# Norm openings with four weight units in four PSUM banks, splits ahead of the row, and first loads in pairs

**Trace summary.** The page is one execution under the profiler, slowest core; times in us unless marked ns, Lnnn a source line. Parts: engine busy times, 40 slices in busy tenths (PEclk is TensorE's granted clock), DMA queues, the critical chain, the costliest instruction groups (busy, mean ns, idle before and its releaser), DMA issues.

```text
span 2149.0 us, 28009 instructions
## 1 busy us (share of the span) xinstructions
PE 2028.1 (94%) x9868; PEld 1684.2 (78%) x9868; DVE 1305.4 (61%) x1906; ACT 748.2 (35%) x1141; POOL 326.3 (15%) x245
## 2 busy tenths in 40 slices
PE   6987897999999799999998999999989999999997
PEld 5866675888888588888887788888767777888886
DVE  5499735333333667777774574765657746647475
ACT  3245343232333332222222342432435533424242
POOL 2565223010111200000001110100100011001002
PEclk9999998999999899999999999999999999999999
DMA  4222241322333011111111233332321022323332
GB/s 170 89 64 69 67 139 45 103 88 98 101 95 98 20 54 45 39 39 39 39 39 40 79 98 98 98 108 88 99 78 40 30 88 79 108 88 98 98 98 79
DMA packets 45864, 168.19 MB, mean 78 GB/s; under 512 B 5217, under 2 KB 5345, under 8 KB 45665
## 3 DMA queue, kind: packets, MB, share of 16 engines
q1 hardware_dynamic: 45648, 165.12, 24.2%
q10 hardware_dynamic: 144, 2.10, 0.3%
HBM read 165.10 MB, written 2.10 MB: 78 GB/s over the span
## 4 chain that ended last, share of the span: by engine, by line
PE 76%; DVE 5%; issue 3%; ACT 2%; POOL 1%; DVEq 0%; POOLq 0%; ACTq 0%
PE ps L248 16%; PE ps L250 16%; PE ps L249 16%; PE ps L260 5%; PE ps L262 5%; PE ps L261 5%; PE ps L548 2%; PE ps L534 2%; PE ps L546 2%; PE ps L1002 1%; PE ps L1027 1%; DVE w_lo L228 1%; PE ps L501 1%; PE ps L1013 1%; PE ps L357 1%
## 5 line engine op out<-in xcount | busy, mean ns | idle before, releaser
L228 DVE TENSOR_TENSOR w_lo<-w_raw,w_hi 128x1024 fp32r<-128x1024 f32 x304 | 419.9, 1381 | 189.5 <-ACT w_hi L223 189.2
L248 PE MATMUL ps<-A_hi,w_hi 128*128 128x512 f32 x1044 | 413.4, 396 | 25.5 <-DVE scr L804 21.7
L249 PE MATMUL ps<-A_lo,w_hi 128*128 128x512 f32 x1044 | 411.0, 394 | 0.0
L250 PE MATMUL ps<-A_hi,w_lo 128*128 128x512 f32 x1044 | 410.6, 393 | 0.0
L223 ACT ACTIVATE w_hi<-w_raw 128x1024 fp32r<-128x1024 f32 x304 | 317.3, 1048 | 201.3 <-PE ps L250 166.7
L248 PE MATMUL ps<-B_hi,w_hi 128*128 128x512 f32 x756 | 296.8, 393 | 7.5 <-DVE scr L804 4.1
L250 PE MATMUL ps<-B_hi,w_lo 128*128 128x512 f32 x756 | 295.6, 391 | 0.0
L249 PE MATMUL ps<-B_lo,w_hi 128*128 128x512 f32 x756 | 295.3, 391 | 0.0
L248 PEld LDWEIGHTS ps<-A_hi,w_hi 128*128 128x128 f32 x1044 | 199.0, 191 | 70.8 <-issue 22.8
L250 PEld LDWEIGHTS ps<-A_hi,w_lo 128*128 128x128 f32 x1044 | 198.9, 191 | 42.3
L249 PEld LDWEIGHTS ps<-A_lo,w_hi 128*128 128x128 f32 x1044 | 199.4, 191 | 41.4
(11 more groups left out here) (263 smaller groups left out, 2836.3 us busy)
## 6 DMA issues: line engine op xcount, KB each, us to landing
w_raw<-d_ws SPq DMA_DIRECT2D x304, 512.0 KB, 3.5
X<-d_xT SPq DMA_DIRECT2D x4, 512.0 KB, 7.5
X<-d_xT ACTq DMA_DIRECT2D x1, 2048.0 KB, 7.9
d_out<-X SPq DMA_DIRECT2D x4, 512.0 KB, 2.7
cst<-d_cst SPq DMA_DIRECT2D x1, 800.0 KB, 10.6
par<-d_par SPq DMA_DIRECT2D x1, 344.5 KB, 3.1
scr<-d_pw SPq DMA_DIRECT2D x1, 256.0 KB, 12.0
small<-d_tail SPq DMA_DIRECT2D x1, 64.0 KB, 11.8
```

The source lines that it names most:

```text
L228: nc.vector.tensor_tensor(w_lo[:, c], raw[:, c], w_hi[:, c].bitcast(F32), ALU.subtract)\
L248: pe.matmul(ps[bank][:], w_hi[:, c], hi, start=k == 0, stop=False)
L249: pe.matmul(ps[bank][:], w_hi[:, c], lo, start=False, stop=False)
L250: last = pe.matmul(ps[bank][:], w_lo[:, c], hi, start=False, stop=k == n - 1)
```

**Old kernel.**

| | before |
|---|---|
| time, median of 3 runs | 2157.93 us (2151.81 to 2162.7) |
| span of the profiled execution | 2149.0 us |
| TensorE matmul busy | 2028.1 us (94%) |
| VectorE busy | 1305.4 us (61%) |
| ScalarE busy | 748.2 us (35%) |
| GpSimd busy | 326.3 us (15%) |
| mean granted TensorE clock | 0.972 |

**Reference program.**

```python
def rmsnorm(x, g):
    xf = x.astype(jnp.float32)
    y = xf * lax.rsqrt(jnp.mean(xf * xf, axis=-1, keepdims=True) + EPS)
    return (y * g.astype(jnp.float32)).astype(x.dtype)
...
        h = rmsnorm(x, norm_mix_pre[l])
        proj = h @ w_in[l]
...
        h = rmsnorm(x, norm_mlp_pre[l])
        f = jnp.square(jax.nn.relu(h @ w_up[l])) @ w_down[l]
...
    u = causal_dwconv(h @ w_up, conv_w) + conv_b
```

**Modification.** Every opening runs four units in four PSUM banks (0, 1 and two that are idle there) before any of them is evacuated; the evacuations of those units read from the bank that `open_bank` gives, and the next units 0 and 1 wait for the evacuation of their own bank (`unit_after_opening`). The order of units, tiles, sums and spread is a function of its own for each kind of opening: `open_loaded` (n0), `open_by_tile` (n1), `open_late` (nf0, kv, n_f1), and code in `second_block_pe` for na, where the products with the narrow `tail` weights move in among the tiles. The two splits that the opening needs (slots 2 and 3) come ahead of the wait for the row on ScalarE and VectorE. The sums of both halves of the squares go into one group of columns, so the mean is one VectorE instruction and not two. At the start of the program each pair of input tiles is followed by a weight unit, and the split of the pooling weights moves behind the first GLU round. The first Q unit of the attention also waits with `unit_after_opening`.

```diff
         def norm_act(act, tag, g, pair, xready, splits=False):
             for m in range(KT):
-                if splits and m in (1, 3):
+                if splits and m % 2:
                     split_hi(act, 0, m // 2)
...
-        def two_units(pe, r, pair, wait, late, n=KT, norm=None):
-            if norm in ("n0", "n1", "na"):
-                unit_wait(pe, r, 0)
-                for k in range(n - late):
-                    part_blocks(pe, 0, 0, pair, k, k + 1, n, wait)
-                    if k == 1:
-                        unit_wait(pe, r, 1)
-                    if k:
-                        part_blocks(pe, 1, 1, pair, k - 1, k, n)
-                part_blocks(pe, 1, 1, pair, n - late - 1, n - late, n)
-            else:
-                for s in range(2):
-                    unit_wait(pe, r, s)
-                    part_blocks(pe, s, s, pair, 0, n - late, n, wait)
-            part_blocks(pe, 0, 0, pair, n - late, n, n, wait).then_inc(S("unit_done0"), 1)
-            if norm:
-                token_sums(pe, norm, KT, 2)
-            part_blocks(pe, 1, 1, pair, n - late, n, n, wait).then_inc(S("unit_done1"), 1)
-            if norm == "n0":
-                pe.wait_ge(S("cst_in"), count("cst_in", 16))
-            if norm:
-                pe.wait_ge(S(norm + "_rt"), count(norm + "_rt", 1))
-                spread(pe, tok[:, NCH:2 * NCH], 3).then_inc(S(norm + "_row"), 1)
+        def two_units(pe, r, pair, wait, late, n=KT):
+            for s in range(2):
+                unit_wait(pe, r, s)
+                part_blocks(pe, s, s, pair, 0, n - late, n, wait)
+            for s in range(2):
+                part_blocks(pe, s, s, pair, n - late, n, n, wait).then_inc(S(f"unit_done{s}"), 1)
+        def open_bank(s, spare):
+            return s if s < 2 else spare + s - 2
+        def open_segment(pe, r, s, pair, first, end, wait, spare):
+            if first == 0:
+                pe.wait_ge(S(f"w_hi{s}"), count(f"w_hi{s}", r + 1))
+                pe.wait_ge(S(f"w_lo{s}"), count(f"w_lo{s}", r + 1))
+                if s < 2:
+                    pe.wait_ge(S(f"evac{s + 2}"), count(f"evac{s + 2}", r))
+            last = part_blocks(pe, open_bank(s, spare), s, pair, first, end, KT, wait)
+            if end == KT:
+                last.then_inc(S(f"unit_done{s}"), 1)
+        def open_row(pe, tag):
+            pe.wait_ge(S(tag + "_rt"), count(tag + "_rt", 1))
+            spread(pe, tok[:, NCH:2 * NCH], 3).then_inc(S(tag + "_row"), 1)
+        def open_loaded(pe, r, pair, tag, spare):
+            wait = pair_wait(tag)(pe)
+            for q in range(4):
+                for s in range(q):
+                    open_segment(pe, r, s, pair, 2 * q, 2 * q + 2, wait, spare)
+                if q < 3:
+                    open_segment(pe, r, q, pair, 0, 2 * q + 2, wait, spare)
+            token_sums(pe, tag, KT, 2)
+            open_segment(pe, r, 3, pair, 0, KT - 2, wait, spare)
+            pe.wait_ge(S("cst_in"), count("cst_in", 16))
+            open_row(pe, tag)
+            open_segment(pe, r, 3, pair, KT - 2, KT, wait, spare)
+        def open_by_tile(pe, r, pair, tag, spare):
+            wait = pair_wait(tag)(pe)
+            for k in range(KT - 2):
+                for s in range(SLOTS):
+                    open_segment(pe, r, s, pair, k, k + 1, wait, spare)
+            for s in range(2):
+                open_segment(pe, r, s, pair, KT - 2, KT, wait, spare)
+                if s == 0:
+                    token_sums(pe, tag, KT, 2)
+            open_segment(pe, r, 2, pair, KT - 2, KT, wait, spare)
+            open_row(pe, tag)
+            open_segment(pe, r, 3, pair, KT - 2, KT, wait, spare)
+        def open_late(pe, r, pair, tag, spare, late=2):
+            wait = pair_wait(tag)(pe)
+            for s in range(SLOTS):
+                if s == 2:
+                    sums_early(pe, tag, KT, 2)
+                elif s == 3:
+                    sums_last(pe, tag, KT, 2)
+                open_segment(pe, r, s, pair, 0, KT - late, wait, spare)
+            for s in range(SLOTS):
+                open_segment(pe, r, s, pair, KT - late, KT, wait, spare)
+                if s == 0:
+                    open_row(pe, tag)
+        def unit_after_opening(pe, r, s, pair):
+            pe.wait_ge(S(f"w_hi{s}"), count(f"w_hi{s}", r + 1))
+            pe.wait_ge(S(f"w_lo{s}"), count(f"w_lo{s}", r + 1))
+            pe.wait_ge(S(f"evac{s}"), count(f"evac{s}", r))
+            blocks(pe, s % 2, s, pair, 0, KT).then_inc(S(f"unit_done{s}"), 1)
...
+        def sums_early(pe, tag, n, bank):
+            pe.wait_ge(S(tag + "_ss"), count(tag + "_ss", n - 2))
+            for c in range(NCH):
+                pe.matmul(ps[bank][:, c:c + 1], SS[:, c * P:(c + 1) * P], ones[:, 0:1], start=c == 0, stop=False)
+        def sums_last(pe, tag, n, bank):
+            pe.wait_ge(S(tag + "_sq"), count(tag + "_sq", n))
+            last_sq = tile(SQ, (n - 1) % 2)
+            for c in range(NCH):
+                last = pe.matmul(ps[bank][:, c:c + 1], last_sq[:, c * P:(c + 1) * P], ones[:, 0:1],
+                                 start=False, stop=c == NCH - 1)
+            last.then_inc(S(tag + "_sum"), 1)
         def token_sums(pe, tag, n, bank):
-            for what, wait_for, last_of in ((SS[:], "_ss", n - 2), (tile(SQ, (n - 1) % 2), "_sq", n)):
-                pe.wait_ge(S(tag + wait_for), count(tag + wait_for, last_of))
-                for c in range(NCH):
-                    col = c + (NCH if wait_for == "_sq" else 0)
-                    last = pe.matmul(ps[bank][:, col:col + 1], what[:, c * P:(c + 1) * P], ones[:, 0:1],
-                                     start=True, stop=True)
-            last.then_inc(S(tag + "_sum"), 1)
+            sums_early(pe, tag, n, bank)
+            sums_last(pe, tag, n, bank)
         def token_mean(dve, tag, bank, n):
             dve.wait_ge(S(tag + "_sum"), count(tag + "_sum", 1))
-            nc.vector.tensor_scalar(tok[:, 24:28], ps[bank][:, 0:NCH], 1.0 / n, EPS, ALU.mult, ALU.add)\
-                .then_inc(S("tok_part"), 1)
-            dve.wait_ge(S("tok_part"), TOK_PART[tag])
-            nc.vector.scalar_tensor_tensor(out=tok[:, 0:NCH], in0=ps[bank][:, NCH:2 * NCH], scalar=1.0 / n,
-                                           in1=tok[:, 24:28], op0=ALU.mult, op1=ALU.add)\
+            nc.vector.tensor_scalar(tok[:, 0:NCH], ps[bank][:, 0:NCH], 1.0 / n, EPS, ALU.mult, ALU.add)\
                 .then_inc(S(tag + "_ms"), 1)
         def token_rsqrt(pool, tag):
...
             for up, down, first, n in ffn_bases(base):
                 def one_round(i, begin):
                     if begin:
-                        two_units(pe, rnd(up, i), inpair, pair_wait(ntag)(pe), 1, norm=ntag)
-                    for s in range(2 if begin else 0, SLOTS):
+                        open_late(pe, rnd(up, i), inpair, ntag, 4)
+                        for s in range(SLOTS):
+                            (unit_after_opening if s < 2 else unit)(pe, rnd(up, 1), s, inpair)
+                        return
+                    for s in range(SLOTS):
                         unit(pe, rnd(up, i), s, inpair)
-                hidden_rounds(pe, up, first, n, one_round)
+                hidden_rounds(pe, up, first, n, one_round, opened=2)
...
                 def one_round(i, begin):
                     for k in range(SLOTS):
                         r = rnd(up, i)
-                        ahead(act, split_hi, r, k)
                         if begin and k == 0:
+                            for ahead_k in range(2):
+                                ahead(act, split_hi, r, ahead_k)
                             norm_row(act, ntag)
                             act.wait_ge(S(t + "_half"), count(t + "_half", 2))
+                        if not begin or k > 1:
+                            ahead(act, split_hi, r, k)
                         q, side = first + 2 * i + k // 2, k % 2
                         act.wait_ge(S(f"evac{k}"), count(f"evac{k}", r + 1))
                         if not begin or k > 1:
...
             dve.wait_ge(S(t + "_half"), count(t + "_half", 2))
             for u in FU:
                 v.memset(u[:, 0:FPAD], 0.0).then_inc(S(t + "_pad"), 1)
+            for k in range(2):
+                ahead(dve, split_lo, rnd(base, 0), k)
             token_mean(dve, ntag, 2, D)
             for up, down, first, n in ffn_bases(base):
                 def one_round(i, begin):
...
                             dve.wait_ge(S(ntag + "_R"), count(ntag + "_R", 1))
                             dve.wait_ge(S(t + "_pad"), count(t + "_pad", 2))
                         q, side = first + 2 * i + k // 2, k % 2
-                        evacuate(dve, r, k, FU[side][:, FPAD:FPAD + T], 1.0, R[:])
-                        ahead(dve, split_lo, r, k)
+                        evacuate(dve, r, k, FU[side][:, FPAD:FPAD + T], 1.0, R[:],
+                                 bank=open_bank(k, 4) if begin else k % 2)
```

(127 more changed lines are left out.)

23 lines of the change are left out of this document (10 added, 13 removed).

**Forecast.** The prediction took TensorE, busy 94% of the span, as the bound. Idle time at six openings summed to 31.6 us; with 2 us taken off, the likeliest gain was 30 us: 2157.9 to 2128 us, range 2113 to 2146.

**Outcome.** The edit hardly moved the run time (+0.41%).

The changed kernel takes 2167.02 us (median of 9 runs, 2162.35 to 2171.17) against 2157.52 us for the kernel before (median of 9): the ratio is 1.0041, with a 95% interval of 1.0024 to 1.0058. It is slower by 0.41%. The forecast was 2128 us.

The account below looks back on a forecast made before the run.

Parts of the forecast that it names:

- No multiplication goes away, so an opening's idle time is the gain: All six openings: each priced as its stretch minus its matmuls' time at the warm pace, 0.222 us each; sum 31.6 us.
- a row that comes later against four finished units: Openings: VectorE must catch up with four evacuations behind the later row; part of 2 us taken off the gain.
- two other terms: Two more weight splits ahead of each row, and later input tiles at the start; in the same 2 us deduction.
- a gain of 1.7, 1.6 and 4.2 us for the last three openings: Last three openings: 15 matmuls in 5.00 us, 20 in 6.00 and 20 in 8.60; the idle time comes back.
- The second opening, 12.2 us: n1: 89 matmuls in 32.00 us, 12.2 us lost; four units on each tile fill the gaps that two leave.
- The third opening, counted at 6 us of 14.0: na: 108 matmuls in 38.00 us, 14.0 us lost; counted as 6 because VectorE has convolution steps after the row.
- The first opening, 5.9 us: First opening: 23 matmuls in 11.00 us, 5.9 us lost at a granted clock of 0.53, counted as gain.
- Two more splits ahead of each row: ScalarE and VectorE: two more weight splits before each row count against the gain, within the 2 us taken off.
- The slower rival: Every opening: splits and fuller queue delay the row, VectorE returns bank waits, some 3 us each; about 2170 us; slower: chance 0.04.

**Why the forecast of 2128 us was wrong.**

The forecast was a gain of 30 us; the kernel lost 9.5. Times of a stage here are read from one trace each, as the start of the same weight split after minus before.

**Main cause.** The change puts the work of units three and four ahead of the norm's row, and with it delays the row by 2.8 to 7.8 us in its stage. Everything that ScalarE and VectorE do with the finished units starts at the row, so the chain from the row to the next unit's weights (10.9 us in a feed-forward opening: copy, two evacuations with their taps, product, split) starts later too, and TensorE, which before had these two units, 48 matmuls, to cover it, has 4.1 us left. In the first feed-forward opening it stands 6.87 us behind the fourth unit and restarts at a granted clock of 0.50, a matmul every 0.43 us instead of 0.227, for the next 5.6 us. With only the order put back in the two feed-forward openings and the attention's, row behind two units and units three and four behind the row in their own banks, the kernel took 2145.5 us, 0.9932 of the kernel before, where the changed kernel is at 1.0041: the row's place in these three openings alone is worth some 1.1%. The chain behind the row stayed 10.9 us long; only its start moved.

**"No multiplication goes away, so an opening's idle time is the gain."** This step failed. The prices were right as sizes of holes: with four units ahead of the row, TensorE no longer waits in front of it. But the matmuls that fill the hole were taken from behind the row, where they covered a second, longer stretch of the other engines' work. The forecast did name "a row that comes later against four finished units", and took 2 us off for it together with two other terms, without a row of the profile to size it. The forecast booked a gain of 1.7, 1.6 and 4.2 us for the last three openings; they measured losses of 6.0, 5.3 and 3.5 us.

**The second opening, 12.2 us.** The filling of the gaps between tiles worked (118 matmuls in a stretch that held 89), and the size was right, but 1.6 us arrived. The fifth unit's weights were split behind two evacuations on ScalarE and VectorE, and TensorE waited 6.21 us for them, then ran 14 matmuls 0.43 us apart. With those splits moved ahead of the evacuations, and the row still 1.8 us late, the stage gained 11.1 us: here the order of the splits was enough. With the row put behind two units instead, the 6.21 us went too, but so did the filling of the gaps, and the stage gained 2.0 us.

**The third opening, counted at 6 us of 14.0 because VectorE has work behind the row.** The doubt was right and too small. That work, not TensorE's, sets when the first head starts; it begins at the row, and the row came 6.0 us later in its stage, behind the narrow products among the tiles and a whole third unit. The stage lost 4.5 us; with the row behind two units, and the narrow products behind the row, it lost 0.4. None of the 6 us arrived even so: a later wait of 6.3 to 6.7 us, 3.77 before, is not explained.

**The first opening, 5.9 us.** 0.8 us arrived, which is not clear of the differences between traces. The row came 7.8 us later, and a wait of 3.62 us for a split stood behind the four units. Moving the split turned it into a wait of 3.35 us for the evacuation, which needs the row; moving the row took the wait away and gained 1.5 us, in a trace that lost 2 us to slow matmuls ahead of the row. What bounds this opening was not isolated.

**"Two more splits ahead of each row", part of the same 2 us.** In the last three openings they cost nothing that shows: with the splits left there and only the row's place undone, all three stages are faster than before. In the second one they do: in the chain of waits of the kernel after, the two splits come right ahead of the power and the spread for the preceding norm's row. That spread starts 2.1 us earlier than before (321.43 against 323.56) in a trace that was 3.8 us ahead, so 1.7 us were lost there. About half of that is the first split, which stands ahead of the mean on VectorE; the other half is the power on GpSimd, which takes 1.93 us beside the second split and took 1.02 us before, with VectorE idle.

```profile
316.99 1.05 ACT w_hi L221
318.06 1.23 DVE w_lo L226
319.44 1.94 POOL tok L406
321.43 2.09 PE ps L412 x8
```

**The slower rival** of the forecast was a row delayed by the splits and the fuller queue ahead of it, handed on by VectorE as waits of some 3 us in each of six openings: 2170 us, with a small chance. It named the direction and the late row, and came within 3 us of the measured 2167, in part by luck: six times 3 us on 2157.9 is 2176, and what brings that to 2170 is not said. What made the rows late was TensorE's order for the most part; the splits show in one place, the 1.7 us above. Four stages lost 3.5 to 6.0 us and two lost nothing. The number that it gives for VectorE, 61% busy over the span, does not decide: the work behind the row is one chain, and VectorE stands idle ahead of the row (6.97 us in the first feed-forward opening) and has that whole chain behind it.

The six stages of the changed kernel add to +16.9 us and the rest of the trace to -0.4. That rest is a -3.0 before the second opening and a +2.6 ahead of the first feed-forward layer, and in both most of it is the granted clock, which differed between the two traces. In the first, the kernel before ran 28 matmuls in 5.99 us at 0.76 where the changed one ran them in 4.64 us at 1.00, and behind the next wait 72 matmuls in 18.3 us at 0.92 instead of 17.0 at 1.00. In the second, the changed kernel ran eight spread matmuls in 2.08 us instead of 1.30 and five more matmuls at the slow pace.

**What to carry to other kernels.**

Before work is moved into a wait, ask what that work covers now: filling one hole with matmuls from behind it opens a hole there, if the other engines' work behind the signal is longer than what TensorE has left (here 10.9 us against 4.1). Where that work is long, put the producer of the signal (here the sums and the spread of the row) as early as its inputs allow, and the filling behind it: in its own banks the filling does not wait for an evacuation before it starts. Where it is short, filling ahead of the signal can pay even so: the second opening gained 11.1 us with its row still late, once the next splits stood first. No run had both, the filled second opening and the early row in the others. Where a weight buffer has as many slots as the opening uses, look at where the refill of the first slot stands in the other engines' programs.

**What the runs showed of the hardware.**

How long TensorE runs slow after a wait differs between traces of the same work. Ahead of the first feed-forward layer both kernels wait 3.06 us for the same operand; then the kernel before runs 8 matmuls at the slow pace (0.43 us each instead of 0.227) and the kernel after 13. The 7.00 us from that restart in the kernel before (TensorE's busy time and matmuls stand behind the length, the granted clock third from the end):

```profile
1162.60:1169.60 7.00, 6.91 (x24) 5.53 (x25) 4.02 (x5) 2.64 (x4) 0.00 (x0) 0.76 0.21 76
```

and in the kernel after:

```profile
1163.20:1170.20 7.00, 6.91 (x19) 5.41 (x20) 4.02 (x5) 2.64 (x4) 0.00 (x0) 0.59 0.27 76
```

That is five matmuls, some 1.1 us, for nothing that the program does. The clock can also be low in one trace and full in another behind nearly the same wait (0.62 and 0.59 us), as in the stretch before the second opening (the same 28 matmuls, before and after):

```profile
234.50:240.50 6.00, 5.99 (x28) 5.11 (x29) 2.17 (x5) 0.00 (x0) 1.93 (x1) 0.76 0.40 133
233.66:238.30 4.64, 4.64 (x28) 4.15 (x29) 2.03 (x4) 0.00 (x0) 1.93 (x1) 1.00 0.35 116
```

In the first of these the pace falls at 237.57 us, from 0.23 to 0.43 us a matmul, while TensorE has run without a gap since 234.51: sixteen products of one column, then five full ones. Here the clock fell without a wait right before it. It also fell around a short wait, with the row behind two units: after a wait of 0.53 us and the thin matmuls around the spread, the eight spread matmuls took 2.08 us instead of 1.16 and the next three ran slow, at a granted clock of 0.50 over these 3.15 us.

The power of the row, four numbers on each partition, took GpSimd, by the profile, 1.02 us where VectorE stood idle beside it (for the norm ahead of the second opening in the kernel before, and in the first feed-forward opening before and after) and 1.93 us where VectorE ran a weight split at the same time (for the norm ahead of the second opening in all four changed kernels).
